# Expert loop with four slots of split weights and six raw slots, in place of three and eight

## The chip, the cores and the metric

One core of a Trainium2 chip runs the whole program. The metric is the device time of one execution in microseconds (us), and the times given are medians over executions.

## The reference, cut to what matters

A decoder block over 512 tokens of width 1024: attention with a convolution beside it, then a mixture of experts (top 4 of 32), a gated embedding and a final norm. The expert part, which the change concerns, is

```python
h = x[toks] @ w_up[e] + b_up[e]                 # 1024 -> 2048
gt, lin = jnp.split(h, 2, axis=-1)
gt = jnp.minimum(gt, SWIGLU_LIMIT)
lin = jnp.clip(lin, -SWIGLU_LIMIT, SWIGLU_LIMIT)
act = gt * jax.nn.sigmoid(SWIGLU_ALPHA * gt) * (lin + 1.0)
return act @ w_down[e] + b_down[e]              # 1024 -> 1024
```

for each of the 32 experts, scaled by the token's gate and summed over each token's four experts. All weights are float32.

## The kernel before, in words

Every engine has its own instruction stream, written out by hand, and streams meet only at counting semaphores (`wait_ge`). There is no scheduler: an instruction whose semaphore is not there yet holds back everything behind it on its engine.

**Chunks.** Expert weights come in chunks of 128 x 2048 float32 (1 MB): eight for the up projection (up0 to up7) and four for the down projection (down0 to down3), 12 an expert. A chunk passes through four stations:

1. SP loads it into a raw slot (`raw_a`, `raw_b`; `RAW` slots in a ring), L356 and L363. It waits until DVE has finished with the chunk that was in that slot (`lo_done`).
2. ACT rounds it to the matmul's float32r format, `w_hi` (L510). It waits for the load (`raw_in`), and for the place in the split ring (`SPLIT` slots): `act.wait_ge(used, c - SPLIT + 1)`, so the chunk `SPLIT` places earlier must have been multiplied.
3. DVE subtracts, `w_lo = raw - w_hi` (L847), and counts `lo_done`, which frees the raw slot.
4. PE multiplies: `w_hi` by the high part of the activations, `w_lo` by it, and `w_hi` by their low part (L1303, L1305, L1307; 12 matmuls a chunk), and counts `used`.

**Order on PE** in expert e: the bias matmuls (L1595), up0 of e, the token list of e+1 (L1546), up1, up2, the transposes of expert e-1's activations (L1560), up3 to up5, the transposes of the gathered tokens of e+1 (L1553), up6, up7, and then down0 to down3 of expert e-1.

**Order on ACT** in expert e: rounding of up0 to up2, the copy of an older expert's result (`y_copy`, L707), up3 to up5, the copy of the transposed activations (`a_hi`, L712), up6, up7, down0, the copy of the transposed tokens (`x_hi`, L718), down1 to down3, and the sigmoid (L723).

**Order on DVE** in expert e: subtraction for up0 to up3, the indices of e+1 (L1140 to L1142), up4, up5, `a_lo` (L1153), up6, up7, down0, `x_lo` (L1147), down1, down2, then `glu_in`, the first part of the activation function (L1159 to L1169, which waits for the end of up7), then down3, and `glu_out` (L1176).

The expert loop is two experts written out ahead (e = 0 and 1), a hardware loop over pairs, and two written out at the end. Twelve earlier chunks (`C0`), of `w_in` and `w_out`, use the same split slots before it. After it come the projection and gate weights (`hi3`, `lo3`), the output gate and the final norm.

Of the kernel before, what the change touches and what calls it, by code (L numbers as in the profile page):

```python
# [32 lines left out]
NB = SEQ // BLK  # L33
RAW, SPLIT = 8, 3
RAW1 = 4
# [28 lines left out]
def build(nc, x, p, w_in, w_out, g_mix, g_ffn, conv_glu_b, conv_dw_w, conv_dw_b, conv_ln_g, conv_ln_b,  # L64
# [3 lines left out]
    with ctx:  # L68
# [18 lines left out]
        raw_a = sb("raw_a", [P, RAW1, 2048])  # L87
        w_hi = sb("w_hi", [P, SPLIT, 2048], F32R)
        w_lo = sb("w_lo", [P, SPLIT, 2048], F32R)
        pos = sb("pos", [P, NT, NB * NE])  # L90
# [65 lines left out]
        with ExitStack() as s2:  # L156
            raw_b = sb("raw_b", [P, RAW - RAW1, 2048], F32, s2)
            g_sb = sb("g_sb", [P, D], F32, s2)
            l_sb = sb("l_sb", [P, D], F32, s2)
            s_sb = sb("s_sb", [P, D], F32, s2)  # L160
            a_hi = sb("a_hi", [P, NK, P], F32R, s2)
            sb("under_r_hi", [P, 128], F32, s2)
            onehot = sb("onehot", [P, NT, BLK], F32, s2)
            xg = sb("xg", [P, D], F32, s2)
            x_hi = sb("x_hi", [P, 2, NK, P], F32R, s2)
            x_lo = sb("x_lo", [P, 2, NK, P], F32R, s2)
            sb("under_rl", [P, 512], F32, s2)
            bup = sb("bup", [64, 2048], F32R, s2)
            y_sb = sb("y_sb", [P, D], F32, s2)
            a_lo = sb("a_lo", [P, NK, P], F32R, s2)  # L170
            sel = sb("sel", [64, P], F32R, s2)
            pos_e = sb("pos_e", [P, NT], F32, s2)
            gidx = sb("gidx", [P, 1], I32, s2)
            didx = sb("didx", [P, 2, 1], I32, s2)
            dsti = sb("dsti", [P, 2, 1], I32, s2)
            gate = sb("gate", [P, 2, 1], F32, s2)

        with ExitStack() as s3:
            s3.enter_context(nc.sbuf_tensor("hold", [P, RAW - RAW1, 2048], F32))
# [12 lines left out]
        pp = raw_b[:, 1:3, :].rearrange("p a (b n) -> p (a b) n", b=2)  # L192
        yb = [raw_b[:, 3, :].rearrange("p (a n) -> p a n", a=2), raw_a[:, 0, :].rearrange("p (a n) -> p a n", a=2)]
        gfin = raw_a[:, 1, 0:D]
# [108 lines left out]
        def _(sp):  # L303
# [100 lines left out]
        def _(pool):  # L404
# [6 lines left out]
            for c in POOL_LO:  # L411
                wait(hi_done, c + 1)
                if c == POOL_LO[0]:
                    wait(lo_done, c)
                nc.gpsimd.tensor_tensor(w_lo[:, c % SPLIT, :], raw_a[:, raw1(c), :], w_hi[:, c % SPLIT, :].bitcast(F32),
                                        ALU.subtract).then_inc(lo_done, 1)
# [72 lines left out]
        def _(act):  # L489
# [14 lines left out]

            def hi(c, slot, raw, count, width=2048, fresh=False):

                act.wait_ge(raw_in[slot[0]], count)
                if not fresh:
                    act.wait_ge(used, c - SPLIT + 1)
                nc.scalar.activation(w_hi[:, slot[1], 0:width], raw[:, 0:width], ACT.Copy).then_inc(hi_done, 1)  # L510

            def hi1(c):
                s = raw1(c)
                hi(c, (s, c % SPLIT), raw_a[:, s, :], 16 * sum(raw1(i) == s for i in range(c + 1)),
                   2 * ATT_W if c < 4 else 2048, c < SPLIT)

# [145 lines left out]
            def run(b):  # L662
# [4 lines left out]
                def split(m, ring, turn):  # L667

                    s = ring % RAW
                    hi(base + m, (s, ring % SPLIT), raw_slot(s), 16 * (raw_before(s) + 1 + blocks * b + turn))  # L670

                def one(e, par, j=None):
                    def sp_chunk(part):
# [3 lines left out]
                        else:  # L677
                            m0 = PER * par - DNC + part
                            split(PER * e - DNC + part, m0 % 24, 3 * j + m0 // RAW)

# [68 lines left out]
            def hi3(i):  # L749
                s = i % RAW  # L750
                hi(base + (C0 + RUN + i), (s, i % SPLIT), raw_slot(s), turns + 16 * (raw_before(s) + 1 + RUN // RAW))

# [69 lines left out]
        def _(dve):  # L822
# [20 lines left out]

            def lo(c, slot, raw, width=2048):

                dve.wait_ge(hi_done, c + 1)
                V.tensor_tensor(w_lo[:, slot, 0:width], raw[:, 0:width], w_hi[:, slot, 0:width].bitcast(F32),  # L847
                                ALU.subtract).then_inc(lo_done, 1)

            def lo1(c):  # L850
                lo(c, c % SPLIT, raw_a[:, raw1(c), :], 2 * ATT_W if c < 4 else 2048)

# [278 lines left out]
            def run(b):  # L1131
# [47 lines left out]
                def one(e, par):  # L1179
# [3 lines left out]
                    def split(part):  # L1183
                        ring = part if first else (PER * par - DNC + part) % 24
                        lo(base + part if first else base + PER * e - DNC + part, ring % SPLIT, raw_slot(ring))

# [25 lines left out]
                lo(base, 0, raw_slot(0))  # L1212
                x_lo_copy(0, 0)
                for u in range(1, SPLIT):
                    lo(base + u, u, raw_slot(u))
                steps(dve, one)
                for d in range(DNC):
                    m = PER * NE - DNC + d
                    lo(base + m, m % SPLIT, raw_slot(m))
                    if d == 2:  # L1220
# [7 lines left out]
            def lo3(i):  # L1228
                lo(base + (C0 + RUN + i), i % SPLIT, raw_slot(i))

# [66 lines left out]
        def _(pe):  # L1297
# [240 lines left out]
            def run(b):  # L1538
# [196 lines left out]
```

## Time and profile before

| | |
|---|---|
| median of 3 executions | 1736.61 us (1736.38 to 1738.38) |
| span of the profiled execution | 1735.9 us |
| time around the span (median less span) | 0.7 us |
| expert loop, in the span | 364 us to 1642 us |

The profiled execution is one execution; its span runs from the first to the last instruction. In the rows below, times are us from the start of the span unless marked ns.

### The profile page before, as it was taken

What the parts mean: (1) busy time and instruction counts of PE and PEld (TensorE: products, weight loads), DVE (VectorE), ACT (ScalarE), POOL (GpSimd) and SP (SyncE); (2) the same over time, 40 slices, a digit from 0 to 9 for tenths busy, and PEclk for the clock granted to TensorE, in tenths of its full rate; (3) what the DMA queues carried; (4) which work ended last, traced back from release to release, by engine and by line L of the source; (5) the groups of instructions that cost most, each with busy time, mean ns of one, the idle gap of its engine ahead of it and who ended that gap; (6) DMA issues with size and microseconds to landing.
All of it is one profiled execution on the core that took longest, in us unless ns stands there. A gap on an engine that the chain in (4) does not pass through costs nothing.

```text
span 1735.9 us, 20814 instructions
## 1 busy us (share of the span) xinstructions
PE 1572.3 (91%) x6960; PEld 1255.5 (72%) x6960; DVE 1429.0 (82%) x1320; ACT 1052.1 (61%) x902; POOL 385.7 (22%) x320
## 2 busy tenths in 40 slices
PE   6795789888999999999999999999999999999786
PEld 5674667776777777777777777777777777777565
DVE  4599995567888888888888888888888888888675
ACT  4235654246766666666676666666667666666544
POOL 0045870012222222222222222222222222220000
PEclk9896558778999999999999999999999999999989
DMA  6121000557888989999988999998998889999551
GB/s 228 49 73 48 1 1 22 216 186 270 324 323 329 333 327 339 332 326 330 341 324 324 331 338 333 338 334 327 333 339 326 326 334 337 330 352 334 203 206 49
DMA packets 93284, 456.37 MB, mean 263 GB/s; under 512 B 13225, under 2 KB 13881, under 8 KB 60409
## 3 DMA queue, kind: packets, MB, share of 16 engines
q1 hardware_dynamic: 83664, 438.19, 68.9%
q0 software_dynamic: 9216, 16.80, 2.5%
q10 hardware_dynamic: 360, 0.86, 0.2%
q8 instruction: 21, 0.34, 0.1%
q14 instruction: 23, 0.18, 0.0%
HBM read 451.60 MB, written 20.97 MB: 272 GB/s over the span
## 4 chain that ended last, share of the span: by engine, by line
PE 63%; DVE 23%; issue 7%; ACT 5%; DMA 1%; SPq 0%; ACTq 0%; DVEq 0%
PE ps L1303 19%; PE ps L1307 18%; PE ps L1305 17%; DVE w_lo L847 6%; ACT w_hi L510 4%; DVE reg_a L964 3%; DVE g_sb L1159 2%; DVE l_sb L1161 2%; PE ps L1595 2%; DVE work L934 2%; PE ps L1560 2%; PE ps L1553 2%; PE ps L1546 2%; DVE m L933 1%; DVE h L1247 1%
## 5 line engine op out<-in xcount | busy, mean ns | idle before, releaser
L847 DVE TENSOR_TENSOR w_lo<-raw_a,w_hi 128x2048 fp32r<-128x2048 f32 (+1 forms) x204 | 464.4, 2291 | 119.0 <-ACT w_hi L510 118.9
L510 ACT ACTIVATE w_hi<-raw_a 128x2048 fp32r<-128x2048 f32 (+1 forms) x208 | 397.5, 1914 | 250.6 <-PE ps L1307 248.5
L847 DVE TENSOR_TENSOR w_lo<-raw_b,w_hi 128x2048 fp32r<-128x2048 f32 x192 | 437.1, 2290 | 87.1 <-ACT w_hi L510 87.1
L510 ACT ACTIVATE w_hi<-raw_b 128x2048 fp32r<-128x2048 f32 x192 | 367.8, 1916 | 198.1 <-PE ps L1307 196.4
L1303 PE MATMUL ps<-w_hi,x_hi 128*128 128x512 f32 x1024 | 293.0, 408 | 2.8 <-DVE w_lo L847 2.8
L1307 PE MATMUL ps<-w_hi,x_lo 128*128 128x512 f32 x1024 | 282.1, 397 | 0.0
L1305 PE MATMUL ps<-w_lo,x_hi 128*128 128x512 f32 x1024 | 281.8, 397 | 0.0
L1307 PEld LDWEIGHTS ps<-w_hi,x_lo 128*128 128x128 f32 x1024 | 193.5, 189 | 47.0
L1305 PEld LDWEIGHTS ps<-w_lo,x_hi 128*128 128x128 f32 x1024 | 193.4, 189 | 46.2
L1303 PEld LDWEIGHTS ps<-w_hi,x_hi 128*128 128x128 f32 x1024 | 184.0, 190 | 49.9 <-issue 10.6
L1303 PE MATMUL ps<-w_hi,a_hi 128*128 128x512 f32 x512 | 165.4, 404 | 56.9 <-DVE w_lo L847 51.8
L1305 PE MATMUL ps<-w_lo,a_hi 128*128 128x512 f32 x512 | 162.0, 397 | 0.0
L1307 PE MATMUL ps<-w_hi,a_lo 128*128 128x512 f32 x512 | 162.0, 397 | 0.0
L1303 PEld LDWEIGHTS ps<-w_hi,a_hi 128*128 128x128 f32 x512 | 94.3, 189 | 91.2 <-DVE w_lo L847 65.4
L461 POOL CAST sel<-cst 64x128 fp32r (+1 forms) x32 | 41.9, 1310 | 493.6 <-PE ps L1307 493.5
L466 POOL DMA_INDIRECT y_rows<-y_sb,dsti x32 | 59.4, 1858 | 370.9 <-ACT y_sb L707 370.9
L443 POOL TENSOR_SCALAR onehot<-cst,pos_e 128x128 f32<-128x128 f32 x124 | 134.9, 1099 | 6.5 <-POOL pos_e L440 6.5
L1307 PEld LDWEIGHTS ps<-w_hi,a_lo 128*128 128x128 f32 x512 | 96.7, 189 | 23.5
L1305 PEld LDWEIGHTS ps<-w_lo,a_hi 128*128 128x128 f32 x512 | 96.8, 189 | 23.4
L964 DVE SCALAR_TENSOR_TENSOR reg_a<-reg_a,par 128x512 f32<-128x512 f32 x60 | 74.9, 1300 | 0.0
L453 POOL DMA_INDIRECT xg<-xn_rows,gidx x32 | 32.8, 1026 | 159.3 <-issue 122.2
L1421 PE MATMUL ps<-cst,rl 128*128 128x128 f32 x80 | 25.4, 441 | 33.0 <-ACT rl L603 33.0
(224 smaller groups left out, 1937.7 us busy)
## 6 DMA issues: line engine op xcount, KB each, us to landing
raw_a<-in_w_up_dram SPq DMA_DIRECT2D x128, 1024.0 KB, 6.6
raw_b<-in_w_up_dram SPq DMA_DIRECT2D x128, 1024.0 KB, 6.6
raw_a<-in_w_down_dram SPq DMA_DIRECT2D x64, 1024.0 KB, 6.0
raw_b<-in_w_down_dram SPq DMA_DIRECT2D x64, 1024.0 KB, 6.0
raw_a<-in_w_in_dram SPq DMA_DIRECT2D x4, 1024.0 KB, 5.5
raw_a<-in_w_out_dram SPq DMA_DIRECT2D x4, 1024.0 KB, 5.0
raw_b<-y_rows SPq DMA_DIRECT2D x4, 1024.0 KB, 5.1
raw_a<-y_rows SPq DMA_DIRECT2D x4, 1024.0 KB, 5.8
```

Of the source, the lines that this page charges most:

```text
L443: i = nc.gpsimd.tensor_scalar(onehot[:, t, :], cst[:, IOTA:IOTA + P], pos_e[:, t:t + 1], None, ALU.is_equal)
L461: nc.gpsimd.tensor_copy(sel[:, :], cst[0:64, bass.ds(EYE + e, 1)].broadcast_to([64, P])).then_inc(sel_in, 1)
L466: pool.indirect_dma_start(y_rows, bass.IndirectOffsetOnAxis(ap=dsti[:, par, 0:1], axis=0), y_sb[:, :], None, bounds_check=TOP * SEQ - 1, o ...
L510: nc.scalar.activation(w_hi[:, slot[1], 0:width], raw[:, 0:width], ACT.Copy).then_inc(hi_done, 1)
L847: V.tensor_tensor(w_lo[:, slot, 0:width], raw[:, 0:width], w_hi[:, slot, 0:width].bitcast(F32), ALU.subtract).then_inc(lo_done, 1)
L934: link(V.match_replace(wk, m8[:, :], wk, TAKEN))
L964: i = V.scalar_tensor_tensor(out=acc[:, j, :], in0=hpad[:, j, k:k + SEQ], scalar=w, in1=acc[:, j, :], op0=ALU.mult, op1=ALU.add)
L1159: V.tensor_scalar(g_sb[:, :], ps[:, 0:2, :].rearrange("p a n -> p (a n)"), LIMIT, None, ALU.min).then_inc(gl_done, 1)
L1161: V.tensor_scalar(l_sb[:, :], ps[:, 2:4, :].rearrange("p a n -> p (a n)"), -LIMIT, LIMIT, ALU.max, ALU.min).then_inc(up_free, 1)
L1303: mm(o, l_hi, r, start=start, stop=False)
L1305: mm(o, l_hi, r, start=False, stop=False)
L1307: i = mm(o, l_lo, r, start=False, stop=stop)
```

## The change

The expert loop gets four split slots instead of three and six raw slots instead of eight. A split slot is a pair (`w_hi`, `w_lo`), so it takes as much room as two raw slots; the total stays. The chunks before the loop and after it keep three split slots (`SPLIT1`), because the fourth lies in memory that the first stages use for other things. The tail's buffers `pp` and `yb[0]`, which were views of raw slots, get names of their own over the same bytes.

```diff
-RAW, SPLIT = 8, 3
+RAW, SPLIT, SPLIT1 = 6, 4, 3
...
-        w_hi = sb("w_hi", [P, SPLIT, 2048], F32R)
-        w_lo = sb("w_lo", [P, SPLIT, 2048], F32R)
+        w_hi = sb("w_hi", [P, SPLIT1, 2048], F32R)
+        w_lo = sb("w_lo", [P, SPLIT1, 2048], F32R)
...
             raw_b = sb("raw_b", [P, RAW - RAW1, 2048], F32, s2)
+            w_hi3 = sb("w_hi3", [P, 2048], F32R, s2)
+            w_lo3 = sb("w_lo3", [P, 2048], F32R, s2)
...
-            s3.enter_context(nc.sbuf_tensor("hold", [P, RAW - RAW1, 2048], F32))
+            sb("under_raw_b", [P, 2048], F32, s3)
+            pp = sb("pp", [P, NT, D], F32, s3)
+            y_in = sb("y_in", [P, 2, D], F32, s3)
...
+        def split_hi(m):
+
+            s = m % SPLIT
+            return w_hi[:, s, :] if s < SPLIT1 else w_hi3[:, :]
+
+        def split_lo(m):
+            s = m % SPLIT
+            return w_lo[:, s, :] if s < SPLIT1 else w_lo3[:, :]
...
                                 sp.wait_ge(used, C0)
+                            elif u >= RAW:
+                                sp.wait_ge(lo_done, up_chunk(base, e, u, first) - RAW + 1)
...
-            def hi(c, slot, raw, count, width=2048, fresh=False):
-
-                act.wait_ge(raw_in[slot[0]], count)
-                if not fresh:
-                    act.wait_ge(used, c - SPLIT + 1)
-                nc.scalar.activation(w_hi[:, slot[1], 0:width], raw[:, 0:width], ACT.Copy).then_inc(hi_done, 1)
+            def hi(s, dst, raw, count, free, width=2048):
+
+                act.wait_ge(raw_in[s], count)
+                if free is not None:
+                    act.wait_ge(used, free)
+                nc.scalar.activation(dst[:, 0:width], raw[:, 0:width], ACT.Copy).then_inc(hi_done, 1)
...
                 def split(m, ring, turn):
 
                     s = ring % RAW
-                    hi(base + m, (s, ring % SPLIT), raw_slot(s), 16 * (raw_before(s) + 1 + blocks * b + turn))
+                    free = base + m - SPLIT + 1
+                    if isinstance(m, int) and m < SPLIT and isinstance(b, int):
+                        free = C0 + m - SPLIT1 + 1 if m < SPLIT1 else C0
+                    hi(s, split_hi(ring), raw_slot(s), 16 * (raw_before(s) + 1 + blocks * b + turn), free)
```

The same `SPLIT` also counts the chunks that are split ahead of expert 0, so one instruction moves there. On ACT, at the start of the expert loop, the rows before the change are (`raw_in0` to `raw_in7` are the landings of the raw slots, `used` counts the multiplied chunks):

```order
L510 ACTIVATE w_hi<-raw_a 128x2048 [waits used,raw_in0]
L510 ACTIVATE w_hi<-raw_a 128x2048 [waits used,raw_in1]
L510 ACTIVATE w_hi<-raw_a 128x2048 [waits used,raw_in2]
L718 ACTIVATE x_hi<-ps 128x512 [waits xt_done] x2
L510 ACTIVATE w_hi<-raw_a 128x2048 [waits used,raw_in3]
L510 ACTIVATE w_hi<-raw_b 128x2048 [waits used,raw_in4]
```

and with the change

```order
L524 ACTIVATE w_hi<-raw_a 128x2048 [waits used,raw_in0]
L524 ACTIVATE w_hi<-raw_a 128x2048 [waits used,raw_in1]
L524 ACTIVATE w_hi<-raw_a 128x2048 [waits used,raw_in2]
L524 ACTIVATE w_hi<-raw_a 128x2048 [waits used,raw_in3]
L735 ACTIVATE x_hi<-ps 128x512 [waits xt_done] x2
L524 ACTIVATE w_hi<-raw_b 128x2048 [waits used,raw_in4]
```

The rounding of the fourth chunk now stands ahead of the copies of the first expert's tokens; on DVE the fourth subtraction moves in the same way.

Inside an expert the order stays. ACT in expert 1, from up4 on, before the change:

```order
L510 ACTIVATE w_hi<-raw_b 128x2048 [waits used,raw_in4]
L510 ACTIVATE w_hi<-raw_b 128x2048 [waits used,raw_in5]
L712 ACTIVATE a_hi<-ps 128x512 [waits at_done] x2
L510 ACTIVATE w_hi<-raw_b 128x2048 [waits used,raw_in6]
L510 ACTIVATE w_hi<-raw_b 128x2048 [waits used,raw_in7]
L510 ACTIVATE w_hi<-raw_a 128x2048 [waits used,raw_in0]
L718 ACTIVATE x_hi<-ps 128x512 [waits xt_done] x2
```

and with the change

```order
L524 ACTIVATE w_hi<-raw_a 128x2048 [waits used,raw_in0]
L524 ACTIVATE w_hi<-raw_a 128x2048 [waits used,raw_in1]
L729 ACTIVATE a_hi<-ps 128x512 [waits at_done] x2
L524 ACTIVATE w_hi<-raw_a 128x2048 [waits used,raw_in2]
L524 ACTIVATE w_hi<-raw_a 128x2048 [waits used,raw_in3]
L524 ACTIVATE w_hi<-raw_b 128x2048 [waits used,raw_in4]
L735 ACTIVATE x_hi<-ps 128x512 [waits xt_done] x2
```

The copies stand between the same chunks; only the raw slots differ. On SP, the loads of expert 0 (from up4) and of expert 1 stood before the change as

```order
L356 DMA raw_b<-in_w_up_dram 128x2048 [waits used]
L356 DMA raw_b<-in_w_up_dram 128x2048 x3
L356 DMA raw_a<-in_w_up_dram 128x2048 [waits lo_done] x4
L356 DMA raw_b<-in_w_up_dram 128x2048 [waits lo_done] x4
L363 DMA raw_a<-in_w_down_dram 128x2x1024 [waits lo_done] x4
```

and stand now as

```order
L370 DMA raw_b<-in_w_up_dram 128x2048 [waits used]
L370 DMA raw_b<-in_w_up_dram 128x2048
L370 DMA raw_a<-in_w_up_dram 128x2048 [waits lo_done] x4
L370 DMA raw_b<-in_w_up_dram 128x2048 [waits lo_done] x2
L370 DMA raw_a<-in_w_up_dram 128x2048 [waits lo_done] x4
L377 DMA raw_b<-in_w_down_dram 128x2x1024 [waits lo_done] x2
L377 DMA raw_a<-in_w_down_dram 128x2x1024 [waits lo_done] x2
```

so up6 and up7 of expert 0 now wait for a slot that DVE frees, where they were loaded ahead.

## Rows read from the trace of the kernel before

**Rows 1.** Page, chain that ended last, share of the span by engine:
```profile
PE 63%; DVE 23%; issue 7%; ACT 5%; DMA 1%; SPq 0%; ACTq 0%; DVEq 0%
```
**Rows 2.** Busy time in 27 whole experts: stretch, length, engines, clock, DMA share, GB/s:
```profile
480.21:1545.46 1065.25, 1020.28 (x4645) 812.91 (x4644) 930.69 (x649) 723.64 (x486) 239.65 (x216) 1.00 0.91 332
```
**Rows 3.** Groups of PE's instructions, 440.7 to 1585 us: count, busy, mean ns, idle before:
```profile
L1303 PE MATMUL ps<-w_hi,a_hi 128*128 128x512 f32 x464 | 149.1, 402 | 48.4 <-DVE w_lo L847 48.4
```
**Rows 4.** Timeline of PE in one expert: start, us, what, idle before it:
```profile
694.45 1.10 PE L1303 MATMUL ps<-w_hi,x_hi 128*128 128x512 f32 x4
...
697.25 1.03 PE L1553 MATMUL ps<-cst,xg 128*128 128x128 f32 x8
...
700.91 1.10 PE L1303 MATMUL ps<-w_hi,x_hi 128*128 128x512 f32 x4
...
703.71 0.63 PE L1303 MATMUL ps<-w_hi,a_hi 128*128 128x512 f32 x2
...
706.51 0.63 PE L1303 MATMUL ps<-w_hi,a_hi 128*128 128x512 f32 x2
...
711.65 0.63 PE L1307 MATMUL ps<-w_hi,a_lo 128*128 128x512 f32 x2
713.94 0.73 PE L1303 MATMUL ps<-w_hi,a_hi 128*128 128x512 f32 x2 [1.67 <-DVE w_lo L847]
714.51 0.63 PE L1305 MATMUL ps<-w_lo,a_hi 128*128 128x512 f32 x2
...
716.93 1.18 PE L1595 MATMUL ps<-bup,sel 64*128 64x512 f32 x4
```
**Rows 5.** Timeline of ACT in the same expert:
```profile
699.27 1.06 ACT L718 ACTIVATE x_hi<-ps 128x512 fp32r<-128x512 f32 x2
...
706.71 1.92 ACT L510 ACTIVATE w_hi<-raw_b 128x2048 fp32r<-128x2048 f32 x1 [0.88 <-PE ps L1307]
```
**Rows 6.** Timeline of DVE in the same expert:
```profile
701.60 1.28 DVE L1147 TENSOR_TENSOR x_lo<-ps,x_hi 128x512 fp32r<-128x512 f32 x2
...
705.86 2.30 DVE L847 TENSOR_TENSOR w_lo<-raw_b,w_hi 128x2048 fp32r<-128x2048 f32 x1 [0.51 <-ACT w_hi L510]
708.09 1.21 DVE L1159 TENSOR_SCALAR g_sb<-ps 128x1024 f32<-128x1024 f32 x1
...
711.60 2.29 DVE L847 TENSOR_TENSOR w_lo<-raw_b,w_hi 128x2048 fp32r<-128x2048 f32 x1
713.81 1.28 DVE L1176 SCALAR_TENSOR_TENSOR l_sb<-l_sb,gate,s_sb 128x1024 f32<-128x1024 f32 x1
715.00 6.69 DVE L847 TENSOR_TENSOR w_lo<-raw_a,w_hi 128x2048 fp32r<-128x2048 f32 x3
```
**Rows 7.** Waits of SP, 440 to 1600 us: total, times, longest:
```profile
SPq L356 <- DVE w_lo L847: 673.0, 232, 5.4
```
**Rows 8.** Loads of up chunks (L356), 440 to 1600 us, issue to landing:
```profile
DMA to landing us min/median/max: 4.6/6.6/8.1
```
**Rows 9.** Loads of down chunks (L363), 440 to 1600 us, issue to landing:
```profile
DMA to landing us min/median/max: 4.8/6.1/8.5
```
**Rows 10.** Four loads issued together (L356), 320 to 345 us, issue to landing:
```profile
DMA to landing us min/median/max: 6.6/9.3/12.1
```
**Rows 11.** Gathers of tokens (L453), 440 to 1600 us, issue to landing:
```profile
DMA to landing us min/median/max: 6.0/6.6/8.9
```
**Rows 12.** Timeline of ACT, first copy of tokens before expert 0:
```profile
360.24 0.60 ACT L718 ACTIVATE x_hi<-ps 128x512 fp32r<-128x512 f32 x1 [5.55 <-PE ps L1553]
```
**Rows 13.** Timeline of PE at the end of the expert loop:
```profile
1619.75 0.73 PE L1303 MATMUL ps<-w_hi,a_hi 128*128 128x512 f32 x2 [1.72 <-DVE w_lo L847]
...
1628.75 1.22 PE L1303 MATMUL ps<-w_hi,a_hi 128*128 128x512 f32 x2 [5.06 <-DVE a_lo L1153]
```
**Rows 14.** Timeline of DVE at the end of the expert loop:
```profile
1613.88 1.22 DVE L1159 TENSOR_SCALAR g_sb<-ps 128x1024 f32<-128x1024 f32 x1
...
1627.41 1.28 DVE L1153 TENSOR_TENSOR a_lo<-ps,a_hi 128x512 fp32r<-128x512 f32 x2
```

More of the change, by code:

```diff
@@ L191, in build @@
             z_lo = sb("z_lo", [P, 2, NK, P], F32R, s3)
-        pp = raw_b[:, 1:3, :].rearrange("p a (b n) -> p (a b) n", b=2)
-        yb = [raw_b[:, 3, :].rearrange("p (a n) -> p a n", a=2), raw_a[:, 0, :].rearrange("p (a n) -> p a n", a=2)]
+        yb = [y_in[:, :, :], raw_a[:, 0, :].rearrange("p (a n) -> p a n", a=2)]
         gfin = raw_a[:, 1, 0:D]
@@ L414, in _ @@
                     wait(lo_done, c)
-                nc.gpsimd.tensor_tensor(w_lo[:, c % SPLIT, :], raw_a[:, raw1(c), :], w_hi[:, c % SPLIT, :].bitcast(F32),
+                nc.gpsimd.tensor_tensor(w_lo[:, c % SPLIT1, :], raw_a[:, raw1(c), :], w_hi[:, c % SPLIT1, :].bitcast(F32),
                                         ALU.subtract).then_inc(lo_done, 1)
@@ L503, in root @@
                 nc.scalar.activation(st[:, 0, 8 + t:9 + t], st[:, 0, 4 + t:5 + t], ACT.Sqrt).then_inc(rs_done, 1)
-            def hi(c, slot, raw, count, width=2048, fresh=False):
-                act.wait_ge(raw_in[slot[0]], count)
-                if not fresh:
-                    act.wait_ge(used, c - SPLIT + 1)
-                nc.scalar.activation(w_hi[:, slot[1], 0:width], raw[:, 0:width], ACT.Copy).then_inc(hi_done, 1)
+            def hi(s, dst, raw, count, free, width=2048):
[3 more added lines that the diff above has]
+                nc.scalar.activation(dst[:, 0:width], raw[:, 0:width], ACT.Copy).then_inc(hi_done, 1)
             def hi1(c):
                 s = raw1(c)
-                hi(c, (s, c % SPLIT), raw_a[:, s, :], 16 * sum(raw1(i) == s for i in range(c + 1)),
-                   2 * ATT_W if c < 4 else 2048, c < SPLIT)
+                hi(s, w_hi[:, c % SPLIT1, :], raw_a[:, s, :], 16 * sum(raw1(i) == s for i in range(c + 1)),
+                   None if c < SPLIT1 else c - SPLIT1 + 1, 2 * ATT_W if c < 4 else 2048)
             act.dma_start(stage[0:TAPS * NJ, :], conv_dw_w[0].rearrange("k (j c) -> (k j) c", j=NJ)).then_inc(s_stage, 16)
@@ L678, in sp_chunk @@
                             m0 = PER * par - DNC + part
-                            split(PER * e - DNC + part, m0 % 24, 3 * j + m0 // RAW)
+                            split(PER * e - DNC + part, m0 % 24, 2 * PER // RAW * j + m0 // RAW)
                     first = isinstance(e, int) and e == 0
@@ L750, in hi3 @@
                 s = i % RAW
-                hi(base + (C0 + RUN + i), (s, i % SPLIT), raw_slot(s), turns + 16 * (raw_before(s) + 1 + RUN // RAW))
+                hi(s, w_hi[:, i % SPLIT1, :], raw_slot(s), turns + 16 * (raw_before(s) + 1 + RUN // RAW),
+                   base + (C0 + RUN + i - SPLIT1 + 1))
             hi3(0)
@@ L842, in normed, with lo @@
                                               op0=ALU.mult, op1=ALU.mult)
-            def lo(c, slot, raw, width=2048):
+            def lo(c, dst, high, raw, width=2048):
                 dve.wait_ge(hi_done, c + 1)
-                V.tensor_tensor(w_lo[:, slot, 0:width], raw[:, 0:width], w_hi[:, slot, 0:width].bitcast(F32),
+                V.tensor_tensor(dst[:, 0:width], raw[:, 0:width], high[:, 0:width].bitcast(F32),
                                 ALU.subtract).then_inc(lo_done, 1)
             def lo1(c):
-                lo(c, c % SPLIT, raw_a[:, raw1(c), :], 2 * ATT_W if c < 4 else 2048)
+                lo(c, w_lo[:, c % SPLIT1, :], w_hi[:, c % SPLIT1, :], raw_a[:, raw1(c), :], 2 * ATT_W if c < 4 else 2048)
             dve.wait_ge(s_gbc, 16)
@@ L1184, in split @@
                         ring = part if first else (PER * par - DNC + part) % 24
-                        lo(base + part if first else base + PER * e - DNC + part, ring % SPLIT, raw_slot(ring))
+                        lo(base + part if first else base + PER * e - DNC + part, split_lo(ring), split_hi(ring), raw_slot(ring))
                     for u in range(UPC):
@@ L1211, in run @@
                         gates_bias(t)
-                lo(base, 0, raw_slot(0))
+                lo(base, split_lo(0), split_hi(0), raw_slot(0))
                 x_lo_copy(0, 0)
                 for u in range(1, SPLIT):
-                    lo(base + u, u, raw_slot(u))
+                    lo(base + u, split_lo(u), split_hi(u), raw_slot(u))
                 steps(dve, one)
@@ L1218, in run @@
                     m = PER * NE - DNC + d
-                    lo(base + m, m % SPLIT, raw_slot(m))
+                    lo(base + m, split_lo(m), split_hi(m), raw_slot(m))
                     if d == 2:
@@ L1228, in lo3 @@
             def lo3(i):
-                lo(base + (C0 + RUN + i), i % SPLIT, raw_slot(i))
+                lo(base + (C0 + RUN + i), w_lo[:, i % SPLIT1, :], w_hi[:, i % SPLIT1, :], raw_slot(i))
             lo3(0)
@@ L1330, in att_products @@
             def att_products(c, a, t, rest, q):
-                k, s, o = 2 * c + a, c % SPLIT, a * ATT_W
+                k, s, o = 2 * c + a, c % SPLIT1, a * ATT_W
                 tt = slice(t * P, (t + 1) * P)
@@ L1387, in conv_products @@
             def conv_products(c, a, j):
-                k, s, o = 4 * (c % 2) + a, c % SPLIT, a * CONV_W + j * P
+                k, s, o = 4 * (c % 2) + a, c % SPLIT1, a * CONV_W + j * P
                 return three([ps[:, j if c < 6 else 4 + j, :]], w_hi[:, s, o:o + P], w_lo[:, s, o:o + P],
@@ L1458, in out_products @@
             def out_products(c, a, t):
-                k, s, o = 2 * (c - 8) + a, c % SPLIT, a * 1024
+                k, s, o = 2 * (c - 8) + a, c % SPLIT1, a * 1024
                 tt = slice(t * P, (t + 1) * P)
@@ L1565, in up @@
                     pe.wait_ge(lo_done, c + 1)
-                    s = ring % SPLIT
+                    wh, wl = split_hi(ring), split_lo(ring)
                     cols = [slice(n * 512, (n + 1) * 512) for n in range(4)]
                     three([ps[:, n, :] for n in range(4)], x_hi[:, par, u, :], x_lo[:, par, u, :],
-                          [w_hi[:, s, n] for n in cols], [w_lo[:, s, n] for n in cols], False, u == UPC - 1).then_inc(used, 1)
+                          [wh[:, n] for n in cols], [wl[:, n] for n in cols], False, u == UPC - 1).then_inc(used, 1)
                 def down(d, c, ring):
                     pe.wait_ge(lo_done, c + 1)
-                    s = ring % SPLIT
+                    wh, wl = split_hi(ring), split_lo(ring)
                     for a in range(2):
@@ L1577, in down @@
                         i = three([ps[:, 4 + n, :] for n in range(2)], a_hi[:, k, :], a_lo[:, k, :],
-                                  [w_hi[:, s, n] for n in cols], [w_lo[:, s, n] for n in cols], k == 0, k == NK - 1)
+                                  [wh[:, n] for n in cols], [wl[:, n] for n in cols], k == 0, k == NK - 1)
                     i.then_inc(used, 1)
```

## The prediction

> **What bounds the kernel now.** I read the chain of waits first: PE holds 63% of it, DVE 23% [rows 1]. Next the busy times over 27 whole experts: 1065.25 / 27 = 39.45 us an expert, PE busy 1020.28 us of it (96%) at a granted clock of 1.00 (2.4 GHz), DVE 930.69 (87%), ACT 723.64 (68%), the DMA engines 0.91 [rows 2]. So PE bounds the loop, but it is interrupted. Third, the groups of PE between 440.7 and 1585 us: one group alone, the down projection's first products, has idle time before it, 48.4 us in 29 experts, all of it waiting for DVE's `w_lo` [rows 3].
>
> Fourth, the timeline of one expert shows where. down0 starts on PE at 703.71, down1 at 706.51: 2.80 us a chunk, 0.467 for a pair of matmuls. down2 ends at 711.65 + 0.47 = 712.12, and down3 starts only at 713.94 [rows 4]. DVE was late: it ended down2's subtraction at about 708.1, did `glu_in` from 708.09, and began down3's subtraction at 711.60 [rows 6]. The reader is to see that `glu_in` (3.51 us, 708.09 to 711.60) stands between down2 and down3 in DVE's order, and that it could have begun at 703.9, when up7 was done, had DVE been through with down2. DVE was not, since ACT rounded each chunk only when the chunk three before it was multiplied: down3 is rounded at 706.71, 0.20 after PE began down1 at 706.51, that is, ended down0 [rows 4, 5]. The three split slots set DVE's pace, and one DVE block too long for them makes the gap.
>
> **What the gap costs.** Start to start, 713.94 - 711.65 = 2.29 where 0.47 is usual: 1.82. The first pair after the gap takes 714.51 - 713.94 = 0.57, again 0.10 over [rows 4]. Together 1.92 to 1.93; without it an expert takes 39.45 - 1.93 = 37.52 us.
>
> **The fourth split slot.** Rounding of a chunk may now start when the chunk *four* before it is multiplied. I walk through the same expert with PE's times up to 712.12 kept, 0.20 us from PE to ACT, 1.92 for a rounding, 2.29 for a subtraction (2.20 apart when they follow each other: (6.69 - 2.29) / 2) [rows 5, 6].
> ACT: down0 may be rounded when up4 is done (694.45): 694.65 to 696.57. The copies of tokens wait for the transposes, which PE begins at 697.25 and ends by 698.04 at 0.79 us, so they end near 698.9 (two copies, 1.06) where before they began at 699.27 [rows 4, 5]. They are in ACT's order ahead of down1, so down1 (free at 697.25) runs 698.9 to 700.8; down2 (up6 done at 700.91) 701.1 to 703.0; down3 (up7 done at 703.71) 703.9 to 705.8.
> DVE: down0 696.6 to 698.9, `x_lo` until 700.2 (1.28), down1 700.9 to 703.2, down2 703.2 to 705.4, `glu_in` 3.51 more, to 708.9, down3's subtraction to 711.2. PE wants it at 712.12. It is 0.9 us early, where it was 1.8 late.
> Behind it `glu_out` takes 1.2 (713.81 to 715.00 before), to 712.4, and the next expert's up0 is subtracted by 714.7; PE wants it after down3 (2.89 with the pair behind the transition) and the bias matmuls (1.1), at 716.1. So that is next in line, 1.4 us early. Were either cover gone, each us of lateness would cost 31 us over the loop. DVE's work stays 930.69 / 27 = 34.5 us of 37.52 (92%) [rows 2]: below PE's, so delays are caught up. ACT has 26.8 us.
>
> **The two raw slots less.** A load is issued when the chunk six before it, not eight, is subtracted; SP spent 673.0 us waiting for just that, so loads are issued as early as slots allow [rows 7]. The tightest is up5 of the next expert: its slot is freed by down3's subtraction (711.2), its rounding comes when up1 is multiplied, 7.7 us after the bias matmuls start, that is 716.93 - 1.93 + 7.7 + 0.2 = 722.9 (an estimate from 2.8 a chunk, 1.1 bias, 0.8 listing, 0.2 restarts). That leaves 11.7 us. Loads took 4.6 to 8.1 and 4.8 to 8.5 us [rows 8, 9]. The load costs nothing while landings stay under 11.7, and PE sees nothing under some 16. The DMA engines move 332 GB/s x 39.45 us = 13.1 MB an expert in 0.91 x 39.45 = 35.9 busy us [rows 2]; in 37.52 us that is 96% busy. This is the thinnest cover: 1.6 us. Four loads issued together landed within 12.1 us [rows 10]. The gather of tokens, at most 8.9 us [rows 11], is issued no later than before, as its indices follow up3's subtraction, which moves ahead.
>
> For the pace the Trainium skill has a rule that speaks against this change. "DMA: Bandwidth & Descriptors", Specifications, puts HBM traffic at about 358 GB/s a core: 13.1 MB then need 36.6 us, still under 37.52, but if the engines kept the same idle share it would be 36.6 / 0.91 = 40.2 an expert and 1736.6 + 31 x 0.75 = 1760 us. The row speaks otherwise: 332 / 0.91 = 365 GB/s while busy is already over 358 [rows 2].
>
> **Start, end and the rest.** Before expert 0 one more rounding (1.92) stands ahead of the token copies; ACT sat idle 5.55 us there [rows 12]. Expert 0's up6 and up7 are now loaded after the first two subtractions; PE has six chunks (16.8 us) ahead of them, against landings of at most 12.1 [rows 10]. Expert 0 has no down part, so no gap. Uncovered, the four edits here would cost at most 1.9 + 2.2 us once. At the end, expert 31 has no token copies: `glu_in`, at 1613.88 [rows 14], moves up by what down2's subtraction does. Down2 may be rounded 2.8 us earlier, so `glu_in` starts near 1611.1, and three subtractions and `a_lo`, which follow `glu_out`, all move with it: 2.8 us for PE's start of 1628.75 in place of the 1.98 of the gap at 1619.75 (1.72 idle) [rows 13]. The tail's loads come two subtractions later (4.4 us), under the last expert's four down chunks (11.2 us); the renamed buffers are the same bytes. Nil.
>
> **Sum.** 30 experts x 1.93 + 2.8 = 60.7 us. On the profiled execution: 1735.9 - 60.7 = 1675.2 of span, 0.7 around it, 1675.9 in all, which is also the median 1736.6 less 60.7. Bounds of this term: if only the idle time shown comes back, 1.67 x 31 = 52, 1684.8; if the end and the restarts give a little more (2.0 each and 3), 63, 1673.6.
>
> **Rivals.**
> *Half the gap stays.* If the copies of tokens on ACT eat the lead, and down1 is rounded as before (about 701.1, two us after 699.27), then DVE has down1 at 703.1, down2 at 705.3, `glu_in` 707.5 to 711.0, down3 to 713.3: 1.2 late in place of 1.8. Gain 0.65 x 31 = 20: 1716 us. For it: the copies do stand there in the order. Against: they wait for PE's transposes alone, which end at 698.0.
> *Nothing changes.* The DMA engines are what sets the pace, and their 9% idle is part of it: 39.45 stays, 1737 us. For it: 0.91 is high. Against: PE's idle time is put down to `w_lo` alone, and SP waits for slots [rows 3, 7].
> *Slower: six slots are too few.* Six chunks pass in one round trip of a slot: landing + 1.92 + 2.29 + 0.1. Two trips an expert: at a landing of 14.5 us that is 37.6 an expert, at 15.4 it is 39.45, and there it decides. At 16 it is 40.6, 31 x 1.15 = 36 us more: 1772. The skill's pace would give 1760, as above. Against: no load took over 8.5 in the loop, even 12.1 four at once, and subtractions space the issues by 2.2 us.
>
> **How the numbers follow.** Full gain 0.84 (1673 to 1685); half 0.07; nothing 0.04; slower 0.05. I take 1676 as the time and 1669 to 1692 as the range: its lower end allows for another 0.2 us an expert in small restarts, its upper end goes beyond the idle-only bound towards the half-gap case, to where a quarter of the gain is lost. Within 0.2% (3.5 us, about what a measurement can tell from no change) 0.04; faster 0.91, slower 0.05.
>
> **What would show it.** In the profile after: 37.5 us from one expert's bias matmuls to the next; no idle time before down3; PE busy almost all of a stretch of whole experts; `glu_in` starting about 1.7 us after up7's end, not 4.4; ACT's `x_hi` copies in front of idle, not behind a rounding; a DMA share near 0.95 and landings under 11. The prediction is wrong if PE waits for `w_lo` before up0 or down3 (DVE full), or ACT waits for DMA in the loop (slots too few).

## The result and the profile after

| | before | after |
|---|---|---|
| median of 4 executions each, same chip | 1737.49 us (1736.38 to 1738.78) | 1673.82 us (1673.00 to 1675.96) |
| ratio, 95% interval | 1 | 0.9635 [0.9621, 0.9648] |
| span of the profiled execution | 1735.9 us | 1670.8 us |

The change takes 63.7 us off. The forecast was 1676.0 us (1669 to 1692).

The lines below are the same views of the changed kernel as the numbered rows above show of the kernel before. The chain of waits, share of the span by engine, answers to [rows 1]: PE's share rose from 63% to 81%, DVE's fell from 23% to 14%.

```profile
PE 81%; DVE 14%; issue 2%; ACT 2%; DMA 1%; SPq 0%; DVEq 0%; ACTq 0%
```

The busy times over 27 whole experts answer to [rows 2] (same columns):

```profile
473.97:1482.69 1008.72, 1008.72 (x4645) 814.85 (x4644) 927.31 (x649) 725.05 (x486) 289.56 (x216) 1.00 0.93 351
```

1008.72 / 27 = 37.36 us an expert, in place of 39.45, and PE is busy all of it. DVE and ACT did the same work as before. The groups of PE in the loop, 430 to 1540 us, answer to [rows 3]; the last column is the idle time before them, and the 48.4 us before the down projection's first products are gone:

```profile
L1321 PE MATMUL ps<-w_hi,x_hi 128*128 128x512 f32 x956 | 270.9, 405 | 0.0
...
L1321 PE MATMUL ps<-w_hi,a_hi 128*128 128x512 f32 x473 | 148.3, 395 | 0.0
```

The timeline of PE in one expert (start, us, what, idle before it) answers to [rows 4]:

```profile
683.24 1.10 PE L1325 MATMUL ps<-w_hi,x_lo 128*128 128x512 f32 x4
684.17 1.07 PE L1321 MATMUL ps<-w_hi,x_hi 128*128 128x512 f32 x4
685.08 1.07 PE L1323 MATMUL ps<-w_lo,x_hi 128*128 128x512 f32 x4
685.99 1.07 PE L1325 MATMUL ps<-w_hi,x_lo 128*128 128x512 f32 x4
686.89 0.63 PE L1321 MATMUL ps<-w_hi,a_hi 128*128 128x512 f32 x2
...
694.83 0.63 PE L1325 MATMUL ps<-w_hi,a_lo 128*128 128x512 f32 x2
695.30 0.63 PE L1321 MATMUL ps<-w_hi,a_hi 128*128 128x512 f32 x2
...
698.13 1.20 PE L1613 MATMUL ps<-bup,sel 64*128 64x512 f32 x4
699.26 0.96 PE L1321 MATMUL ps<-w_hi,x_hi 128*128 128x512 f32 x3
```

The same expert on ACT and on DVE answers to [rows 5, 6]:

```profile
681.14 1.09 ACT L735 ACTIVATE x_hi<-ps 128x512 fp32r<-128x512 f32 x2 [1.31 <-PE ps L1571]
682.11 1.93 ACT L524 ACTIVATE w_hi<-raw_b 128x2048 fp32r<-128x2048 f32 x1
684.37 1.92 ACT L524 ACTIVATE w_hi<-raw_a 128x2048 fp32r<-128x2048 f32 x1 [0.33 <-PE ps L1325]
687.09 1.92 ACT L524 ACTIVATE w_hi<-raw_a 128x2048 fp32r<-128x2048 f32 x1 [0.81 <-PE ps L1325]
```

```profile
686.32 2.29 DVE L865 TENSOR_TENSOR w_lo<-raw_a,w_hi 128x2048 fp32r<-128x2048 f32 x1
688.53 1.22 DVE L1177 TENSOR_SCALAR g_sb<-ps 128x1024 f32<-128x1024 f32 x1
...
692.23 2.28 DVE L865 TENSOR_TENSOR w_lo<-raw_a,w_hi 128x2048 fp32r<-128x2048 f32 x1
694.43 1.27 DVE L1194 SCALAR_TENSOR_TENSOR l_sb<-l_sb,gate,s_sb 128x1024 f32<-128x1024 f32 x1
695.62 4.48 DVE L865 TENSOR_TENSOR w_lo<-raw_a,w_hi 128x2048 fp32r<-128x2048 f32 x2
```

The reader is to see three things. `glu_in` starts at 688.53, 1.64 us after up7 is done (686.89), where it started 4.4 us after it. down3's subtraction ends at 692.23 + 2.28 = 694.51, and PE comes to it at 695.30 with no idle time. And down3 is now rounded when up7 is done (687.09), not when down0 is.

The landings of the up chunks (L370) and the down chunks (L377), 430 to 1540 us, answer to [rows 8, 9]:

```profile
DMA to landing us min/median/max: 4.7/6.6/9.1
```

```profile
DMA to landing us min/median/max: 6.1/9.1/10.4
```

The median of the down chunks grew by 3.0 us, the up chunks' stayed. The smallest time between a landing in the loop and the rounding that needs it was 4.2 us (12.1 before), and ACT never waited for a load there.

**Where the 65.1 us of span came from.** The two profiled executions differ by 65.1 us of span, a little more than the medians (63.7). A period is the time between the bias matmuls of consecutive experts. The 29 periods from expert 2 on went from 1144.2 to 1083.4 in all (60.8), expert 1's from 45.6 to 43.4 (2.2). What lies ahead of expert 1 got 1.9 shorter, what follows expert 31's bias 0.1.

### The profile page after: what moved, and what is told of

Read it like the earlier page. It is cut to its first block, busy times and chain, and to the rows that moved or that the text cites. A ratio compares the mean times of both kernels' runs of the same rounds, so it can differ in the third digit from the quotient of the medians.

```text
span 1670.8 us, 20828 instructions
## 1 busy us (share of the span) xinstructions
PE 1559.2 (93%) x6960; PEld 1257.9 (75%) x6960; DVE 1425.1 (85%) x1320; ACT 1053.4 (63%) x902; POOL 444.8 (27%) x320
## 4 chain that ended last, share of the span: by engine, by line
PE 81%; DVE 14%; issue 2%; ACT 2%; DMA 1%; SPq 0%; DVEq 0%; ACTq 0%
PE ps L1321 24%; PE ps L1323 23%; PE ps L1325 23%; DVE reg_a L982 3%; PE ps L1613 2%; DVE work L952 2%; PE ps L1571 2%; PE ps L1578 2%; PE ps L1564 2%; DVE m L951 1%; DVE w_lo L865 1%; DVE h L1265 1%; DVE lg L1010 1%; DMA h<-in_x_dram 0%; ACT sq L790 0%
## 5 line engine op out<-in xcount | busy, mean ns | idle before, releaser
L865 DVE TENSOR_TENSOR w_lo<-raw_a,w_hi 128x2048 fp32r<-128x2048 f32 (+1 forms) x268 | 607.9, 2286 | 102.8 <-ACT w_hi L524 102.6
L524 ACT ACTIVATE w_hi<-raw_a 128x2048 fp32r<-128x2048 f32 (+1 forms) x272 | 520.4, 1916 | 197.2 <-PE ps L1325 193.2
L865 DVE TENSOR_TENSOR w_lo<-raw_b,w_hi 128x2048 fp32r<-128x2048 f32 x128 | 290.3, 2286 | 39.7 <-ACT w_hi L524 39.7
L524 ACT ACTIVATE w_hi<-raw_b 128x2048 fp32r<-128x2048 f32 x128 | 245.6, 1919 | 66.7 <-PE ps L1325 66.7
L480 POOL DMA_INDIRECT y_rows<-y_sb,dsti x32 | 145.9, 4559 | 312.7 <-ACT y_sb L724 312.7
L1321 PE MATMUL ps<-w_hi,a_hi 128*128 128x512 f32 x512 | 161.8, 398 | 4.3 <-DVE a_lo L1171 4.3
L467 POOL DMA_INDIRECT xg<-xn_rows,gidx x32 | 64.0, 1999 | 61.8 <-issue 35.5
L457 POOL TENSOR_SCALAR onehot<-cst,pos_e 128x128 f32<-128x128 f32 x124 | 74.1, 609 | 6.5 <-POOL pos_e L454 6.5
L735 ACT ACTIVATE x_hi<-ps 128x512 fp32r<-128x512 f32 x64 | 34.9, 597 | 47.4 <-PE ps L1571 47.4
```

What stands on the lines that cost most here:

```text
L457: i = nc.gpsimd.tensor_scalar(onehot[:, t, :], cst[:, IOTA:IOTA + P], pos_e[:, t:t + 1], None, ALU.is_equal)
L467: pool.indirect_dma_start(xg[:, :], None, xn_rows, bass.IndirectOffsetOnAxis(ap=gidx[:, 0:1], axis=0), bounds_check=SEQ - 1, oob_is_err=Fa ...
L480: pool.indirect_dma_start(y_rows, bass.IndirectOffsetOnAxis(ap=dsti[:, par, 0:1], axis=0), y_sb[:, :], None, bounds_check=TOP * SEQ - 1, o ...
L524: nc.scalar.activation(dst[:, 0:width], raw[:, 0:width], ACT.Copy).then_inc(hi_done, 1)
L735: nc.scalar.activation(x_hi[:, par, 4 * q:4 * q + 4, :], ps[:, 6 + q, :].rearrange("p (k c) -> p k c", k=4), ACT.Copy).then_inc(xhi_done, 1)
L865: V.tensor_tensor(dst[:, 0:width], raw[:, 0:width], high[:, 0:width].bitcast(F32), ALU.subtract).then_inc(lo_done, 1)
```

## The experiments

Each kernel ran on one chip beside the kernel before, and each ratio is against that.

**Six raw slots with three split slots.** The same file with one number changed back:

```diff
-RAW, SPLIT, SPLIT1 = 6, 4, 3
+RAW, SPLIT, SPLIT1 = 6, 3, 3
```

> The changed kernel with three split slots in the loop again and its six raw slots kept: the loss of raw slots alone. Theory A (the gain comes from the fourth split slot; six raw slots cover every load): 39.45 us an expert with the gap before down3 back, the time of the kernel before, 1737 us, within 0.2%. Theory B (six raw slots already cost something that the fourth split slot hides): above 1745 us, with ACT waiting for loads in the loop.

Measured: 1740.20 us (1739.45 to 1741.63), before 1737.39; ratio 1.0016 [1.0006, 1.0025]. PE's group of [rows 3], over the same stretch, still waits:

```profile
L1321 PE MATMUL ps<-w_hi,a_hi 128*128 128x512 f32 x464 | 149.1, 402 | 48.3 <-DVE w_lo L865 48.3
```

The gap is where it was, and the periods from expert 2 on are 39.44 to 39.48, but for the last (39.52), as in the kernel before. So the gain is the split slot's. With two raw slots less and no fourth split slot the whole takes 2.8 us more (0.16%, interval 0.06% to 0.25%). In the profiled execution this shows in no period of the loop; what follows expert 31's bias matmuls took 153.3 us in place of 150.9.

**Four split slots with four raw slots.** This moves the number of raw slots until the round trip of a slot should bind (the tail's fifth load keeps a place and a semaphore of its own):

```diff
-RAW, SPLIT, SPLIT1 = 6, 4, 3
+RAW, SPLIT, SPLIT1 = 4, 4, 3
```

> The changed kernel with four raw slots in place of six (the tail's fifth chunk keeps a slot of its own). A raw slot's round trip is landing + 1.92 + 2.29 + 0.1, three of them an expert with four slots. Theory A (round trip of a slot decides, and six leave several us of it unused): at 37.36 us an expert the landing may take 37.36 / 3 - 4.3 = 8.15 us; landings of the changed kernel ran from 4.7 to 10.3 us, so ACT now waits for some loads and an expert takes 37.4 to 38.6 us: 1675 to 1712. Theory B (the number of raw slots doesn't matter at all, the split slots do everything): 1674, no wait for loads. Theory C (DMA engines, at 96% busy, need the slots as queue): above 1737.

Measured: 1685.62 us (1681.50 to 1686.96); ratio 0.9699 [0.9683, 0.9715]; periods 37.34 to 38.10, mean 37.62, in the profiled execution, which was the fastest of the four. The groups of ACT in the loop, 430 to 1540 us:

```profile
L524 ACT ACTIVATE w_hi<-raw_a 128x2048 fp32r<-128x2048 f32 x354 | 679.1, 1919 | 272.7 <-DMA raw_a<-in_w_up_dram 178.8 <-DMA raw_a<-in_w_down_dram 83.5 <-PE ps L1325 9.3
```

ACT now waits for loads, 262 us over 29 experts, 9.0 each; it has 37.4 - 26.9 = 10.5 us an expert to spare, so PE feels only 0.3. Three round trips an expert at 37.62 leave 12.54 - 1.92 - 2.29 - 0.1 = 8.2 us for a landing; they took 6.7 (up) and 7.5 us (down) in the median, and at most 9.6. So some loads overran and most did not. That fits the rule by which the slower rival was priced, and the 37.4 to 38.6 us expected from it; how long landings would have to be for six slots to bind wasn't tested.

**Where an extra 0.16 us comes from: alignment.** The period is 37.36 us, where taking the gap away was to leave 37.52. In these matmuls the expert's weights are the moving operand (`128x512` in a row), and the activations are the stationary one, which is loaded ahead of each (`128*128`). The timeline of the changed kernel above shows that up7, a chunk of the fourth split slot, has its groups of four matmuls 0.91 apart (684.17, 685.08, 685.99), where the chunk ahead of it has 0.93 (683.24 to 684.17). Start to start the matmuls of the fourth slot are 226.7 ns apart, those of the other three 233.4; before, all were 233.4. By the order and sizes in which the kernel allots its tensors, the fourth slot starts at a multiple of 64 bytes in its partition, the others 32 bytes beside one. Two kernels move that, with 8 floats of padding ahead of `w_hi` (the first three slots on a multiple, the fourth not), and with a second padding behind the small tables (all four on a multiple):

```diff
         raw_a = sb("raw_a", [P, RAW1, 2048])
+        sb("pad1", [P, 8])
         w_hi = sb("w_hi", [P, SPLIT1, 2048], F32R)
```

> The changed kernel with 32 bytes of padding ahead of the split slots: slots 0 to 2 (w_hi, w_lo) now begin on a multiple of 64 bytes in each partition, w_hi3, w_lo3 and what follows no longer do. In the changed kernel as it is, it is the other way round, and matmuls whose moving operand lies in slot 3 start 226.7 ns apart, the others 233.4. Theory D (the 64-byte boundary decides the pitch): the pitches change places, nine chunks an expert gain 12 x 6.7 ns, three lose it: 37.36 - 0.48 = 36.9 us an expert, 15 us less in all, 1659. Theory E (the place in memory or the neighbours decide): pitches stay, 1674.

> The changed kernel with 32 bytes of padding ahead of the split slots and 32 behind them, so that all four split slots begin on a multiple of 64 bytes. Theory D: 226.7 ns for all chunks, 37.36 - 9 x 0.08 = 36.64 us an expert, 23 us less, 1651, if DVE still keeps ahead (its subtraction for down3 was 0.8 us early at 37.36). Theory E: 1674. If DVE doesn't keep ahead: idle time of PE before down3 or up0, and 1655 to 1670.

Measured: 1674.26 us (1673.14 to 1677.07), ratio 0.9629 [0.9613, 0.9645], and 1675.18 us (1674.38 to 1675.51), ratio 0.9635 [0.9619, 0.9651]; periods 37.37 and 37.39. In both only the fourth slot is at 226.7 ns. up6 and up7 with the paddings both in:

```profile
683.10 1.18 PE L1323 MATMUL ps<-w_hi,x_hi 128*128 128x512 f32 x4
684.11 1.09 PE L1325 MATMUL ps<-w_lo,x_hi 128*128 128x512 f32 x4
685.05 1.09 PE L1327 MATMUL ps<-w_hi,x_lo 128*128 128x512 f32 x4
685.98 1.08 PE L1323 MATMUL ps<-w_hi,x_hi 128*128 128x512 f32 x4
686.90 1.07 PE L1325 MATMUL ps<-w_lo,x_hi 128*128 128x512 f32 x4
687.81 1.07 PE L1327 MATMUL ps<-w_hi,x_lo 128*128 128x512 f32 x4
```

The matmuls did not change pace with the alignment: the theory of the 64-byte boundary fell.

**Where the extra comes from: place.** The fourth slot lies in the upper part of each partition, which the loop's tensors fill from byte 127,104 on; the other three lie at 74,080 to 123,232. This kernel puts the third slot up there too, into the room of the raw slots 4 and 5, and those into its old place (the tail's fifth load gets a name of its own over the same bytes and waits until the slot is multiplied):

```diff
-            raw_b = sb("raw_b", [P, RAW - RAW1, 2048], F32, s2)
+            w_hi2 = sb("w_hi2", [P, 2048], F32R, s2)
+            w_lo2 = sb("w_lo2", [P, 2048], F32R, s2)
...
-            return w_hi[:, s, :] if s < SPLIT1 else w_hi3[:, :]
+            return w_hi[:, s, :] if s < 2 else (w_hi2, w_hi3)[s - 2][:, :]
```

> The changed kernel with places exchanged: split slot 2 moves into the memory of raw slots 4 and 5, beside slot 3, and these raw slots into slot 2's old memory. Sizes and waits stay, but for the tail's last weight load, which waits for the loop's end. Theory F (matmuls are 6.7 ns closer together where the moving operand lies in that upper part of the memory, as the stationary one does): six fast chunks an expert in place of three, 3 x 12 x 6.7 ns = 0.24 us an expert, 7.5 us in all, 1666. Rival (it is something else about the fourth slot): 1674, or only slot 3 fast.

Measured: 1668.62 us (1667.87 to 1670.41), ratio 0.9606 [0.9590, 0.9622], the fastest kernel of the study; period 37.15. up1 (second slot) and up2 (third):

```profile
667.13 1.10 PE L1331 MATMUL ps<-w_lo,x_hi 128*128 128x512 f32 x4
668.06 1.10 PE L1333 MATMUL ps<-w_hi,x_lo 128*128 128x512 f32 x4
668.99 1.07 PE L1329 MATMUL ps<-w_hi,x_hi 128*128 128x512 f32 x4
669.90 1.07 PE L1331 MATMUL ps<-w_lo,x_hi 128*128 128x512 f32 x4
670.81 1.08 PE L1333 MATMUL ps<-w_hi,x_lo 128*128 128x512 f32 x4
```

The third slot's matmuls are now 226.7 ns apart too, those of the first two slots as far apart as before, and an expert is 0.21 us shorter. What moved is the place of these weights (and, in exchange, of two raw slots, which no matmul reads), with the activations, in the upper part too, where they were. Whether the weights' place alone decides, or that both operands lie in the same part, wasn't tried.

**How much cover DVE has.** One more DVE instruction in `glu_in`, 1.08 us, whose result nothing uses, first in the changed kernel, then in the kernel before:

```diff
+                    V.reduce_sum(junk[:, 0:1], cst[:, 0:896], AX.X).then_inc(junk_done, 1)
```

> The changed kernel with one more DVE instruction in glu_in, a sum over 896 float32 of constants into an unused tile, about 1.0 us. It changes no result. Theory A (DVE is 0.8 us early at down3 and 1.4 at up0, work beyond that shows in full): 0.2 to 0.4 us an expert, 6 to 12 us in all, 1680 to 1686. Rival (DVE has slack over the whole expert, 34.5 of 37.4 us, and takes it): nothing, 1674.

Measured: 1681.56 us (1681.14 to 1683.35), ratio 0.9681 [0.9665, 0.9697]; period 37.60. DVE from `glu_in` to down3, and PE at down3:

```profile
691.29 1.22 DVE L1179 TENSOR_SCALAR g_sb<-ps 128x1024 f32<-128x1024 f32 x1
...
693.56 1.08 DVE L1185 TENSOR_REDUCE junk<-cst 128x1 f32<-128x896 f32 x1
...
695.74 2.29 DVE L867 TENSOR_TENSOR w_lo<-raw_a,w_hi 128x2048 fp32r<-128x2048 f32 x1
```

```profile
698.10 0.72 PE L1326 MATMUL ps<-w_hi,a_hi 128*128 128x512 f32 x2
```

The subtraction ends at 698.03, and PE starts down3 0.07 later. `glu_in` takes 4.45 us (691.29 to 695.74) in place of 3.70 (688.53 to 692.23): the instruction is 1.08 us long but makes the subtraction only 0.75 later, as the one behind it takes 1.22 instead of 1.39. Of the 0.79 us that the subtraction was early, 0.75 are used, and PE begins to feel it: the cover is what the timeline showed. The 0.24 us that an expert got longer are not all lateness at down3. From down3's start to the bias matmuls PE needs 2.94 us in place of 2.83; the other 0.13 are spread over the chunks ahead of down3, where nothing waits for DVE, and their cause is open.

> The kernel before with the same extra DVE instruction (about 1.0 us) in glu_in. Theory A (DVE's lateness after glu_in sets the gap): the gap grows by all of it, 1.0 us an expert, 31 us in all, 1768. Rival (DVE's slack takes it): 1737.

Measured: 1786.56 us (1786.15 to 1787.09), ratio 1.0283 [1.0266, 1.0301]: 49.7 us more than before, not about 31. The periods are 40.5, 40.5 and 41.9 us in turn. PE at down3 in two experts:

```profile
766.14 0.74 PE L1308 MATMUL ps<-w_hi,a_hi 128*128 128x512 f32 x2 [2.56 <-DVE w_lo L849]
766.71 0.63 PE L1310 MATMUL ps<-w_lo,a_hi 128*128 128x512 f32 x2
...
769.14 1.20 PE L1600 MATMUL ps<-bup,sel 64*128 64x512 f32 x4
```

```profile
806.64 1.22 PE L1308 MATMUL ps<-w_hi,a_hi 128*128 128x512 f32 x2 [2.56 <-DVE w_lo L849]
807.66 1.05 PE L1310 MATMUL ps<-w_lo,a_hi 128*128 128x512 f32 x2
...
811.05 1.20 PE L1600 MATMUL ps<-bup,sel 64*128 64x512 f32 x4
```

and the two stretches behind the gap (length, busy PE, weight loads, DVE, ACT, POOL, granted clock, DMA share, GB/s):

```profile
766.10:769.90 3.80, 3.76 (x15) 2.84 (x16) 3.80 (x3) 0.65 (x1) 0.00 (x0) 1.00 0.67 224
806.60:810.40 3.80, 3.76 (x10) 3.00 (x11) 3.80 (x3) 0.00 (x0) 0.00 (x0) 0.58 0.71 220
```

The gap is the same, 2.56 us, but in every third expert the clock behind it is down, mostly 1.2 in place of 2.4 GHz. From down3's start to the bias matmuls it takes 4.41 us instead of 3.00. So an expert costs 1.05 us more for the longer gap (40.5 against 39.45) and 1.41 / 3 = 0.47 for the clock; 31 x 1.52 = 47 of the 49.7 us. The step of the expectation that failed is that a longer gap costs only its length: it left out the clock.

**`glu_in` behind down3 in the kernel before.** The gap comes from one block in DVE's order, so this puts it elsewhere:

```diff
                     split(UPC + 2)
-                    glu_in(e, par)
                     split(UPC + 3)
+                    glu_in(e, par)
```

> The kernel before (three split slots, eight raw), with one exchange in DVE's order: down3's subtraction stands ahead of glu_in. Theory A (with three split slots DVE has no lead, and glu_in makes whatever stands behind it late): the gap leaves down3 and appears before the next expert's up0, since glu_in (3.5 us) and glu_out (1.2) now follow each other; an expert takes 39.3 to 40.1 us, 1733 to 1757 in all. Rival (the gap belongs to down3 alone, its rounding or its load): it vanishes, 37.5 us an expert, 1677.

Measured: 1785.26 us (1784.14 to 1786.12), ratio 1.0273 [1.0256, 1.0290]. down3 no longer waits; up0 does:

```profile
727.34 1.19 PE L1595 MATMUL ps<-bup,sel 64*128 64x512 f32 x4
730.59 2.08 PE L1303 MATMUL ps<-w_hi,x_hi 128*128 128x512 f32 x4 [2.05 <-DVE w_lo L847]
732.46 1.59 PE L1305 MATMUL ps<-w_lo,x_hi 128*128 128x512 f32 x4
```

```profile
730.59:733.88 3.29, 3.29 (x8) 2.63 (x9) 3.29 (x2) 1.36 (x2) 1.04 (x1) 0.55 0.61 197
```

The gap is where theory A put it, but the kernel is slower than the 1733 to 1757 us expected. The gap is 2.05 us, 0.38 longer than the one it replaces, and the clock behind it is 0.55; over the 3 us behind each of the 30 such gaps it was 0.50 to 0.62. The first two groups take 1.87 and 1.42 where the next chunk's first takes 1.01 and 0.93 is usual: 1.35 lost. 0.38 + 1.35 = 1.7, against periods of 40.95 to 41.25, that is 1.5 to 1.8 over 39.45. With three split slots that block left a gap in both of the places tried, and the price of the second was the clock, which the expectation had left out; the fourth slot takes the gap away with the block where it was.

## Why the prediction was right, and where its sizes were off

**The gap and its cause: right.** The prediction said that three split slots, not DVE's load of 34.5 us, made the gap, as `glu_in` could not start when its input was there. With four slots it starts 1.64 us after up7 (predicted 1.7), and PE's idle time is nil. The kernel with three split and six raw slots shows that no other part of the change does it.

**The walk: right within about 0.1 us.** down3's subtraction was 0.8 us early (predicted 0.9; `glu_in` took 3.70 us where 3.51 were counted), and the kernel with the extra instruction used up 0.75 of it before PE felt it. Behind it, up0 of the next expert is subtracted by 695.62 + 4.48 - 2.20 = 697.90, and PE starts it at 699.26: 1.36 early (predicted 1.4). The token copies start at 681.14 behind 1.31 us of idle time, waiting for PE's transposes alone, and `x_lo` follows; the half-gap rival, in which they eat the lead, did not come.

**The period: right in kind, the term too small.** "37.52 us an expert" became 37.36. The gap term was 1.93 and the saving 2.09. What it left out is the speed of the matmuls on the fourth slot. Three chunks of 12 matmuls at 6.7 ns less would be 0.24, and one more slot moved up gave 0.21 measured. If the fourth slot gave the same, the gap is worth 1.88, 0.05 less than the 1.93. Over 29 experts: 60.8 against 56.0. The range did allow for another 0.2 us an expert, but for small restarts, which was not the reason.

For the pace of matmuls the Trainium skill ("TensorE: Matmul & The Clock Gate", in the part "Wait — 56ns, not 53.3ns?") has 215.7 ns start to start at 512 columns and 2.4 GHz. This case's traces show 233.4 and 226.7 in a stream where each matmul has a weight load of its own. By this figure of the Trainium skill an expert's 144 matmuls of this kind would take, as an estimate, some 2.3 us less than they do; the measurement decides.

**Start and end: right at the step, then given back.** In expert 31 PE starts down0 at 1560.98, 40.93 us after its bias matmuls, against 43.77 before: 2.8 earlier, as predicted. But the stretch from those bias matmuls to the end is only 0.1 shorter (150.8 against 150.9). Behind the loop ACT, and PE with it, came to the projection later:

```profile
1578.71 1.91 ACT L524 ACTIVATE w_hi<-raw_a 128x2048 fp32r<-128x2048 f32 x1 [2.50 <-issue]
```

```profile
1560.98 1.22 PE L1321 MATMUL ps<-w_hi,a_hi 128*128 128x512 f32 x2 [4.35 <-DVE a_lo L1171]
...
1584.37 1.22 PE L1321 MATMUL ps<-w_hi,p_hi 128*128 128x512 f32 x2 [7.95 <-DVE p_lo L1252]
```

Before, ACT's pause at this place was 0.41 and PE's 5.27. The pause waits for nothing that the profile shows. It differs between the kernels of this study whose code there is the same: from expert 31's bias matmuls to the end they took 150.8 to 153.3 us (155.3 and 155.8 in the two kernels with a larger gap). Its cause is open; I did not try to find it. "Sum 60.7" thus stands against 65.1 on the profiled executions (63.7 by the medians), and part of the agreement is luck, as errors cancel: the 29 periods came out 4.8 us better, the end 2.7 worse. The start, where I counted nothing, came out 1.9 shorter, of which some 1.6 lies ahead of the loop and before anything the change touches (ACT's first rounding for the loop begins at 347.57 in place of 349.20).

**The loads: right that they cost nothing, with sizes off.** The tightest chunk is up5, as predicted, with 10.8 us from issue to rounding in place of 11.7. I let landings keep the spread of [rows 8, 9]; the down chunks' worst went from 8.5 to 10.4, but those have 12.2 us or more, and up5's took at most 5.2. That leaves at least 4.2 us everywhere. The DMA share became 0.93, not 0.96: the same 13.1 MB (351 GB/s x 37.36 us) went through in 34.7 busy us rather than 35.9. While busy that is 351 / 0.93 = 377 GB/s, before 365. By the 358 GB/s a core of the Trainium skill ("DMA: Bandwidth & Descriptors", Specifications) at an unchanged idle share the kernel would, as an estimate, have come to 1760 us; the trace does not agree, and that rival fell with "nothing changes". The slower rival's condition did not come: landings in the loop took at most 10.4 us, against the 14.5 from which six slots would bind. That too few raw slots can bind is shown with four of them.

## What to carry to other kernels

When an engine waits for a producer that is busy 87% of the time, look for the instruction that could not start though its input was there. A ring one slot too short can set such a pace, and here one slot of that ring was worth more than two of another. Then read what is late next and by how much. Here that lead is 0.8 us; an added instruction that used up 0.75 of it bore the reading out, and showed too that an instruction's length is not the delay it makes. A gap on PE should be priced with the clock of what follows it, not by its length alone.

## What the runs showed of the hardware

- The pace of float32r matmuls with 512 columns depended on where in the partition their moving operand, the expert's weights, lies: 226.7 ns start to start in slots at 127,104 to 159,872, 233.4 ns at 74,080 to 123,232, at the same granted clock of 1.00. The stationary operand lay above both in all runs. A shift by 32 bytes changed nothing. In this kernel the second slot moved up was worth 0.21 us an expert.
- Gaps of 1.67 us on PE left the clock at 1.00 in the kernel before. Gaps of 2.56 us at down3 were followed by a stretch at 0.58 in one expert of three, and gaps of 2.05 us before up0 by one at about 0.55 each time; each such stretch cost about 1.4 us on top of the gap. So the length of the gap alone did not decide; what did is open.
- ACT could wait 9.0 us an expert for loads with PE losing 0.3, as long as it had 10.5 us to spare.
